# GpSimd weights the later stages' modulation and the output weights during attention instead of VectorE in the own-tile stage

## The edit

The own-tile stage keeps the four `w_in` jobs alone, each with a buffer of its own (two of them lie in the memory that later holds the output weights). In attention GpSimd loads 128 x 512 pieces one at a time into one buffer and multiplies and adds them in two instructions. Eight steps "mod" are put into TensorE's plan at the tiles in places 3 to 10 of the order; VectorE adds the bias to their results. The loads of constants into `KT` and `KC` are issued at earlier tiles.

```diff
     cols, modcol, banks, ident, ones = m.cols, m.modcol, m.banks, m.ident, m.ones
-    NB, NU, NS, NR = 3, 2, 2, 3
+    NB, NU, NS, NR = 3, 2, 2, 4
     Wown = sb("Wown", [128, 8, 1048], BF16, st)
     BIAS = sb("BIASown", [128, 1048], F32, st)
-    wst = [sb("wring%d" % j, [128, 2048], F32, st) for j in range(NR)]
+    wst = [m.early[:, j * 2048:(j + 1) * 2048] for j in range(2)] + [sb("wring%d" % j, [128, 2048], F32, st)[:] for j in range(2)]
...
-    JOBS = ([("in", j) for j in range(4)] + [("ada", n) for n in range(4)] + [("out", j) for j in range(4)]
-            + [("ada", n) for n in range(4, 16)])
-
-    AT = [[4 + 2 * i, 5 + 2 * i] if i < 4 else [8 + i] for i in range(NOWN)]
-
-    def chunks_of(i):
-        return [JOBS[j][1] for j in AT[i] if JOBS[j][0] == "ada"]
 
...
                 e.dma_start(out=m.mp_scr[i - 1, :, :], in_=mp[b][:]).then_inc(d_st[b], 16)
-            if i == 5:
-
-                e.wait_ge(v_wo, 8)
-                e.dma_start(out=gab[:], in_=m.bada[:, 5120:6144].broadcast_to([128, 1024])).then_inc(d_gab, 16)
-            if i in (6, 9):
-                g = (i - 6) // 3
+            if i in (1, 4):
+                g = (i - 1) // 3
                 a = 64 * (1 - g)
                 e.dma_start(out=m.KT[g][a:a + 64, :].rearrange("p (k n) -> p k n", k=8),
                             in_=m.auxl_d.rearrange("p s n -> p (s n)").unsqueeze(1).broadcast_to([64, 8, 2048])).then_inc(d_aux, 16)
-            if i == 11:
+            if i == 7:
                 e.wait_ge(g_kc, 2)
...
-        e.wait_ge(v_mod, NOWN)
-        e.dma_start(out=m.ga_scr[1:2, :], in_=gab[0:1, :]).then_inc(d_end, 16)
-        e.wait_ge(d_end, 32)
+        e.wait_ge(d_end, 16)
...
     def pool(e):
-        for j, (what, n) in enumerate(JOBS):
-            if j >= NR:
-                last, l = JOBS[j - NR]
-                if last == "in":
-                    e.wait_ge(v_w, 2 * l + 2)
-                    e.wait_ge(v_bi, 2 * l + 2)
-                elif last == "ada":
-                    e.wait_ge(v_acc, 8 * l + 8)
-                else:
-                    e.wait_ge(v_wo, 2 * l + 2)
-            if what == "in":
-                src, k = win_v[:, 2 * n:2 * n + 2, 0:1024], 2
-            elif what == "out":
-                src, k = wout_v[:, 2 * n:2 * n + 2, :], 2
-            else:
-                src, k = wada_v[:, :, 2048 + 256 * n:2304 + 256 * n], 8
-            e.dma_start(out=wst[j % NR][:].rearrange("p (k n) -> p k n", k=k), in_=src).then_inc(d_j[j % NR], 16)
-            if j == NR - 1:
-                for g in range(2):
-                    a = 64 * (1 - g)
-                    e.memset(m.KC[g][a:a + 64, :], 0.0).then_inc(g_kc, 1)
-                    e.wait_ge(g_kc, g + 1)
+        for n in range(NR):
+            e.dma_start(out=wst[n].rearrange("p (k n) -> p k n", k=2), in_=win_v[:, 2 * n:2 * n + 2, 0:1024]).then_inc(d_j[n], 16)
+        for g in range(2):
+            a = 64 * (1 - g)
+            e.memset(m.KC[g][a:a + 64, :], 0.0).then_inc(g_kc, 1)
+            e.wait_ge(g_kc, g + 1)
 
...
-    def pe_mod(e, n):
-
-        e.wait_ge(v_acc, 8 * n + 8)
-        if n >= 1:
-            e.wait_ge(v_mod, n)
-        if n < 4 or n >= 12:
-            mm = e.matmul(banks[7][:, 0:256], lhsT=ones[:], rhs=acc[n % 2][:], start=True, stop=True)
-        else:
-            for h in range(2):
-                mm = e.matmul(banks[7][:, 256 + h:257 + h], lhsT=acc[n % 2][:, h * 128:(h + 1) * 128], rhs=ones[:, 0:1], start=True, stop=True)
-        mm.then_inc(p_mod, 1)
...
-    def add_mod(e, n):
-        e.wait_ge(p_mod, n + 1)
-        if n < 4 or n >= 12:
-            e.wait_ge(d_gab, 16 if n < 4 else 32)
-            c = (n % 4) * 256
-            e.tensor_tensor(out=gab[:, c:c + 256], in0=banks[7][:, 0:256], in1=gab[:, c:c + 256], op=ALU.add).then_inc(v_mod, 1)
-        else:
-            c = 2 * (n - 4)
-            e.tensor_tensor(out=modcol[:, 16 + c:18 + c], in0=banks[7][:, 256:258], in1=bcol2[:, c:c + 2], op=ALU.add).then_inc(v_mod, 1)
...
-    def job(e, j):
-        what, n = JOBS[j]
-        e.wait_ge(d_j[j % NR], 16 * (j // NR + 1))
-        w = wst[j % NR]
-        if what == "in":
-            for h in range(2):
-                k, src = 2 * n + h, w[:, h * 1024:(h + 1) * 1024]
-                e.tensor_scalar(out=Wown[:, k, 0:1024], in0=src, scalar1=cols[:, 24 + k:25 + k], scalar2=None, op0=ALU.mult).then_inc(v_w, 1)
-                weigh(e, BIAS[:, 0:1024], src, modcol[:, k:k + 1], k, v_bi, k).then_inc(v_bi, 1)
-        if what == "ada":
-            if n >= 2:
-                e.wait_ge(p_mod, n - 1)
-            for k in range(8):
-                weigh(e, acc[n % 2][:], w[:, k * 256:(k + 1) * 256], cols[:, k:k + 1], 8 * n + k, v_acc, k).then_inc(v_acc, 1)
-        if what == "out":
-            if n == 0:
-                e.wait_ge(v_mod, 4)
-            for h in range(2):
-                e.tensor_tensor(out=m.Woutb[:, 2 * n + h, :], in0=w[:, h * 1024:(h + 1) * 1024], in1=gab[:], op=ALU.mult).then_inc(v_wo, 1)
+    def weigh_in(e, n):
+
+        e.wait_ge(d_j[n], 16)
+        for h in range(2):
+            k, src = 2 * n + h, wst[n][:, h * 1024:(h + 1) * 1024]
+            e.tensor_scalar(out=Wown[:, k, 0:1024], in0=src, scalar1=cols[:, 24 + k:25 + k], scalar2=None, op0=ALU.mult).then_inc(v_w, 1)
+            weigh(e, BIAS[:, 0:1024], src, modcol[:, k:k + 1], k, v_bi, k).then_inc(v_bi, 1)
 
...
                 add_h(e, i // 4 + 1)
-            if i >= 1:
-                for n in chunks_of(i - 1):
-                    add_mod(e, n)
-            for j in AT[i]:
-                job(e, j)
-        for n in chunks_of(NOWN - 1):
-            add_mod(e, n)
-        e.wait_ge(v_mod, NOWN)
-        e.scalar_tensor_tensor(out=cols[:, 32:40], in0=modcol[:, 24:32], scalar=1.0, in1=cols[:, 16:24], op0=ALU.add, op1=ALU.mult)
...
     Vflat = m.Vsel[:].rearrange("p a g d -> p (a g d)")
+    cols, modcol, ones = m.cols, m.modcol, m.ones
+    wld, acc, gab = sb("wld", [128, 512], F32, st), sb("acc", [128, 512], F32, st), sb("gab", [128, 512], F32, st)
+    bcol2 = sb("bcol2", [128, 16], F32, st)
+    d_w, d_gab, d_ga = sem("at_d_w"), sem("at_d_gab"), sem("at_d_ga")
...
+        if what == "mod":
+            return [0.15] * 4 if 2 <= n < 6 else [0.45] * 2
...
+        return {"head": 1.5, "topk": 3.2, "outT": 3.6, "mixT": 0.9, "mod": 0.9}[what]
...
+    MOD0 = 3
...
+                if MOD0 <= k < MOD0 + 8:
+                    steps.append(("mod", k, k - MOD0))
...
+            if k in (MOD0 + 6, MOD0 + 7):
+                h = k - MOD0 - 6
+                e.wait_ge(f_rel, FI["mod", MOD0 + 6 + h, 6 + h] + 1)
+                e.dma_start(out=m.ga_scr[1:2, h * 512:(h + 1) * 512], in_=gab[0:1, :]).then_inc(d_ga, 16)
...
+        e.wait_ge(d_ga, 32)
...
+    def pe_mod(e, n, j):
+
+        if j == 0:
+            e.wait_ge(g_acc, 8 * n + 8)
+        o = bank(n % 2)
+        if 2 <= n < 6:
+            return e.matmul(o[:, j:j + 1], lhsT=acc[:, j * 128:(j + 1) * 128], rhs=ones[:, 0:1], start=True, stop=True)
+        return e.matmul(o[:, j * 256:(j + 1) * 256], lhsT=ones[:], rhs=acc[:, j * 256:(j + 1) * 256], start=True, stop=True)
...
+        if what == "mod":
+            mm = pe_mod(e, n, j)
...
+    def pool_bias(e, n):
+        col = 2048 + 512 * n
+        e.dma_start(out=gab[:], in_=m.bada[:, col:col + 512].broadcast_to([128, 512])).then_inc(d_gab, 16)
+
+    def pool_mod(e, n):
+
+        for k in range(8):
+            if n + k > 0:
+                e.wait_ge(g_acc, 8 * n + k)
+            if n in (1, 2) and k == 0:
+                e.wait_ge(g_wo, 8 * n)
+            e.dma_start(out=wld[:], in_=m.wada[k * 128:(k + 1) * 128, 2048 + n * 512:2560 + n * 512]).then_inc(d_w, 16)
+            e.wait_ge(d_w, 16 * (8 * n + 8 * min(n, 2) + k + 1))
+            if k == 0:
+                if n >= 1:
+                    e.wait_ge(p_f, FI["mod", MOD0 + n - 1, n - 1] + 1)
+                e.tensor_scalar(out=acc[:], in0=wld[:], scalar1=cols[:, 0:1], scalar2=None, op0=ALU.mult).then_inc(g_acc, 1)
+            else:
+                e.tensor_scalar(out=wld[:], in0=wld[:], scalar1=cols[:, k:k + 1], scalar2=None, op0=ALU.mult).then_inc(g_mul, 1)
+                e.wait_ge(g_mul, 7 * n + k)
+                e.tensor_tensor(out=acc[:], in0=wld[:], in1=acc[:], op=ALU.add).then_inc(g_acc, 1)
+
+    def pool_out(e, hf):
+
+        for k in range(8):
+            e.wait_ge(g_acc, 8 * hf + 8)
+            if 8 * hf + k > 0:
+                e.wait_ge(g_wo, 8 * hf + k)
+            e.dma_start(out=wld[:], in_=m.w_out[k * 128:(k + 1) * 128, hf * 512:(hf + 1) * 512]).then_inc(d_w, 16)
+            e.wait_ge(d_w, 16 * (16 * hf + 8 + k + 1))
+            if k == 0:
+                e.wait_ge(f_rel, FI["mod", MOD0 + hf, hf] + 1)
+            e.tensor_tensor(out=m.Woutb[:, k, hf * 512:(hf + 1) * 512], in0=wld[:], in1=gab[:], op=ALU.mult).then_inc(g_wo, 1)
+
     def pool(e):
         e.memset(mb[:], 0.0).then_inc(g_z, 1)
```

(53 more changed lines are left out.)

## The computation

```python
mod = c @ w_ada[l] + b_ada[l]
sh1, sc1, ga1, sh2, sc2, ga2 = [m[:, None, :] for m in jnp.split(mod, 6, axis=-1)]
h = rms_norm(x, norm1_g[l]) * (1.0 + sc1) + sh1
...
x = x + ga1 * hybrid_mixer(h, w_in[l], w_pool[l], pool_scale[l], q_gain[l], kc_gain[l],
                           ks_gain[l], kw_gain[l], cmp_k, cmp_v, w_out[l])
h = rms_norm(x, norm2_g[l]) * (1.0 + sc2) + sh2
x = x + ga2 * (jnp.square(jax.nn.relu(h @ w_ff1[l])) @ w_ff2[l])
```

## Where the time went without the edit

| | |
|---|---|
| median of 3 runs | 3083.44 us |
| the profiled execution's own time | 3087.4 us |
| its span on the slowest core | 3086.3 us |
| TensorE (PE) busy | 2582.5 us, 84% |
| VectorE (DVE) busy | 1317.1 us, 43% |
| ScalarE (ACT) busy | 1767.3 us, 57% |
| GpSimd (POOL) busy | 170.8 us, 6% |
| HBM read | 194.34 MB |

### One profiled run, no edit

One profiled execution on the slowest core, in us unless ns is written; L12 is line 12 of the kernel. 1 busy time (PEld: TensorE's weight loads), 2 busy tenths in 40 slices (PEclk: granted clock), 3 DMA queues, 4 the chain that ended last, 5 costly groups with the idle time before them and its releaser, 6 DMA issues. The chain is left out here.

```text
span 3086.3 us, 48679 instructions; the slowest of 8 cores (3073.0 to 3086.3 us)
## 1 busy us (share of the span) xinstructions
PE 2582.5 (84%) x14676; PEld 1189.1 (39%) x14676; DVE 1317.1 (43%) x2884; ACT 1767.3 (57%) x2563; POOL 170.8 (6%) x168
## 2 busy tenths in 40 slices
PE   6597778878488469999999999999898568999999
PEld 2254444444245223444434443444333234333333
DVE  1355454454376541313213222333344435666665
ACT  0465655555211159999999999999886313111111
POOL 0000000000110100000000000000000011112110
PEclk8688898888778689999999999999999789999999
DMA  5844444444367301101011000000000072212202
GB/s 151 173 126 109 117 106 111 111 108 109 93 191 219 88 3 26 24 4 26 1 24 23 3 22 22 20 18 18 20 16 22 15 197 78 52 42 68 45 12 110
DMA packets 149452, 210.29 MB, mean 68 GB/s; under 512 B 73330, under 2 KB 106610, under 8 KB 148883
## 3 DMA queue, kind: packets, MB, share of 16 engines
q1 hardware_dynamic: 131252, 164.02, 20.1%
q0 software_dynamic: 17952, 43.15, 6.0%
HBM read 194.34 MB, written 25.45 MB: 71 GB/s over the span
## 5 line engine op out<-in xcount | busy, mean ns | idle before, releaser
L1695 ACT ACTIVATE PT<-bk 128x1024 bf16<-128x1024 f32 x1168 | 1137.7, 1024 | 154.6 <-PE bk L1563 95.2
L1563 PE MATMUL bk<-MQ,KT 128*128 128x512 bf16 x2176 | 654.9, 381 | 24.9 <-DVE MQ L1788 16.1
L1582 PE MATMUL bk<-PT,Vsel 128*128 128x512 bf16 x2176 | 641.1, 378 | 11.0 <-DVE osb L1731 8.5
L1582 PEld LDWEIGHTS bk<-PT,Vsel 128*128 128x128 bf16 x2176 | 207.7, 97 | 281.7 <-issue 42.0
L1998 ACT ACTIVATE rst<-bk 128x512 f32<-128x512 f32 x128 | 76.3, 597 | 411.3 <-PE bk L1947 376.6
L1563 PEld LDWEIGHTS bk<-MQ,KT 128*128 128x128 bf16 x2176 | 163.2, 97 | 261.0 <-issue 211.0
L1962 PE MATMUL bk<-W2b,hid 128*128 128x512 bf16 x1024 | 241.5, 378 | 20.4 <-DVE x L2067 17.4
L1747 DVE TENSOR_SCALAR rsc<-bk 128x1 f32<-128x1 f32 x128 | 19.9, 156 | 543.0 <-PE bk L1605 543.0
L1947 PE MATMUL bk<-hT,W1b 128*128 128x512 bf16 x1024 | 225.5, 379 | 11.3 <-ACT rst L1998 7.5
L476 PE MATMUL bk<-Wkv,xT 128*128 128x512 bf16 (+1 forms) x1024 | 226.4, 370 | 0.0
L2067 DVE TENSOR_TENSOR x<-bk,x 128x512 f32<-128x512 f32 x256 | 176.4, 691 | 79.4 <-PE bk L1962 62.1
(11 more groups left out here) (214 smaller groups left out, 2953.9 us busy)
## 6 DMA issues: line engine op xcount, KB each, us to landing
Woutb<-xr SPq DMA_DIRECT2D x128, 512.0 KB, 4.3
wring<-w_ada POOLq DMA_DIRECT2D x16, 1024.0 KB, 8.3
w2st<-w_ff SPq DMA_DIRECT2D x32, 512.0 KB, 4.5
W1b<-w_ff POOLq DMA_DIRECT2D x8, 1024.0 KB, 9.0
x<-xr SPq DMA_DIRECT2D x16, 512.0 KB, 5.8
out<-x SPq DMA_DIRECT2D x16, 512.0 KB, 2.7
Woutb<-w_ada SPq DMA_DIRECT2D x2, 2048.0 KB, 15.7
wst<-w_ada SPq DMA_DIRECT2D x2, 2048.0 KB, 18.6
```

What stands on the lines that cost most here:

```text
L1563: mm = e.matmul(o, lhsT=lk, rhs=MQ[p][g][:, s_ // 16, :], start=True, stop=(mk is None))
L1582: mm = e.matmul(OB[g], lhsT=lv, rhs=PT[n % NPT][:, g * 512:(g + 1) * 512], start=(idx == 0), stop=(idx == nb - 1))
L1695: e.activation(out=PT[n % NPT][:], in_=SC[n % 2][:], func=AF.Exp).then_inc(a_e, 1)
```

## On the chip

The changed kernel took 3075.12 us, the median of 20 runs (3057.93 to 3208.82); the kernel before took 3085.12 us, also the median of 20 (3080.53 to 3252.99). It is faster by more than its uncertainty and far from 2%.

A forecast was written before the change was run, and what follows sets the result against it. The prediction took VectorE, shared between tiles and weight jobs, to limit the own-tile stage, and nearly full ScalarE and TensorE to limit attention. It summed 3083 - 41 + 5 to about 3047 us, range 3028 to 3072.

The forecast's parts named there:

- The 41 us that were to be removed: Own-tile stage: 28 us from the tiles up to 1000.22, 5 from the last tiles, about 8 behind the last output.
- 33 us in the tiles: Own-tile stage: 13 tiles in some 110 us instead of about 138, giving 28 us; the last tiles give 5 more.
- the rows that the forecast quoted: Profile rows of the own-tile stage: TensorE busy 14.10 of 20 us at clock 0.83, read as VectorE shared with weight jobs.
- An undisturbed tile: Own-tile stage: 8.42 us from one projection to the next before; estimated at 8.0 us on TensorE alone.
- The weight job behind the last tile: After the last tile's output (1033.58) VectorE does the last weight job until 1042.65; about 8 us of that go.
- the charge of 5 us for attention: Attention: eight small TensorE steps, some 5 us of TensorE, fitted into a plan with few gaps; 5 us added.
- GpSimd kept up: Attention: load, multiply and add some 6.5 us; tightest stretch 94 us against tiles of 109 to 117 blocks; TensorE rarely waits.
- the 1270 that were estimated: GpSimd in attention: about 1270 ns for a 128x512 instruction, from 2540 ns for 128x1024.
- The strongest rival: Attention: GpSimd's chain twice as long, TensorE waits at two or three tiles, about 90 us each; slower by over 2%: 0.05.

## Review

### Why the forecast was right in direction and wrong in size

**The main cause of the gain.** The kernel is 0.54% faster because the own-tile stage lost VectorE's weighting, the 16 MB of modulation loads and TensorE's sums of the products: from its first projection to its last it fell from 172.4 to 140.4 us. With all later costs left out as well (no added steps and no GpSimd work in attention), the kernel was 1.26% (39 us, 95% interval 33 to 45) faster than before.

**The 41 us that were to be removed came out near the right size, but by luck.** The forecast put them all on VectorE's jobs: 33 us in the tiles and 8 behind the last one. The tiles gave 32.0 us, but not for that reason. With seven of eight weighting instructions taken out of the modulation jobs and all loads kept, the stage took 170.0 us and the kernel was as fast as before (ratio 0.9989, 0.9974 to 1.0003). With the loads cut to an eighth and all weighting kept it took 159.5 us and gained 0.35%. The two tiles that carried two modulation jobs each were long by VectorE (17.2 and 14.3 us, 9.5 each without the weighting), the two near a 2 MB table load by DMA (17.2 and 13.2 us, 9.7 and 8.4 with small loads); where VectorE alone was made lighter these two got worse (19.5 and 18.6 us), with one more of the 1 MB weight loads in flight at each table load. Some 6.6 of the 32.0 us belong to neither suspect alone; TensorE's sums, 8.7 us of its time in this stretch, are among them, and no kernel took these out alone. The clue to the loads was in the rows that the forecast quoted: the stretch with TensorE at 14.10 of 20 us had a DMA share of 1.03. It was read as VectorE's.

**An undisturbed tile** was forecast at 8.0 us on TensorE; it took 7.59, since one of TensorE's sums per tile went as well. The weight job behind the last tile was forecast to give 8 us back and gave 3.9: from the last output copy to the first instruction of the next stage it was 10.75 us (1033.58 to 1044.33) and is 6.81 us (991.27 to 998.08), since the gates' sigmoid and their store, issued at 994.32, come behind that copy anyway. Attention started 40.7 us earlier in the profiled execution, which looks like the forecast, but 4.2 us of that lie ahead of the first projection, where nothing was changed.

**The step that failed is the charge of 5 us for attention.** The forecast counted eight small steps, some 5 us of TensorE, as fitted into a plan with few gaps, and nothing for GpSimd's work beside it. Measured, attention grew by 9.8 us (1346.8 to 1356.6, mean of the cores). With the steps kept and GpSimd's work removed it was 1357.2; with GpSimd's work kept and the steps removed it was 1347.3. So the steps cost it, twice the charge. Two things went wrong: the steps are longer than was counted (TensorE's own busy time grew by 9.0 us on core 5, not 5), and none of it was hidden, although TensorE was idle for over 100 us of attention. By the times of the whole kernel the steps cost 12 us and GpSimd's work 5, together 17 where 5 were charged. How an added step delays the rest was seen at one place: a step stood behind VectorE's copy out of the same bank, and ScalarE, 1206 of 1360 us busy in this stage, then waited 0.77 us for the next score matmul. That the other microseconds come about in the same way is not shown; 2.1 of them fall into a tile that holds no step.

**GpSimd kept up, as forecast.** A 256 KB load landed in 3.04 us (median; 3 were assumed), and in the chain that weights the modulation most rounds of load, multiplication and addition took 6.6 to 6.8 us, where 6.5 were forecast. The multiplication took 1560 ns; the 1270 that were estimated from 2540 ns for a two-operand product of the double size held for the two-operand instructions (1260 and 1263). GpSimd waited for TensorE, and no wait the other way round is in the trace. The strongest rival, a chain twice as slow at 3150 us, didn't occur.

**What remains.** 3047 us was forecast, and the gain is about 17 us (12 to 21) where 36 were expected. Of the missing 19 us, 5 to 7 are the steps' excess over the 5 us, 3 to 5 GpSimd's work (about 2 ahead of attention and at most 1.3 in it by the traces, 5 by the times), and about 2 the removed part (39 in place of 41). Some 5 to 9 us stay unexplained. The 5 us for GpSimd's work are not shown by the times: the intervals of the kernels with and without it overlap (0.9858 to 0.9925 and 0.9854 to 0.9893). The changed kernel with its tables loaded later, which does all the work too, gained 22 us (14 to 29) against the kernel before on its own chip, just what the account 39 - 12 - 5 gives; so part of the rest may be scatter between runs and chips; that is not shown. The profiled executions alone would mislead: the mean of their cores fell by 28.7 us, but the one of the changed kernel was a good one (mean of its cores 3051.8 us, against 3056.7 over the 12 executions that the ratio uses). The range of 3028 to 3072 us was 3 us too low for the median of all runs, 3075.12; the ratio alone would put the changed kernel at about 3068 us, inside it. What was missed is the size of the gain, less than half of the forecast.

### What to carry to other kernels

When a stage shows a busy engine and a full DMA side by side, take each away alone before crediting one: here neither alone gave more than 0.35% of the whole, and both, with TensorE's sums, gave 1.26%. Lightening the engine that paces a ring of loads lets the ring run further ahead, and whoever shares the DMA engines can pay for it: here a tile's 256 KB behind a 2 MB table took 22.4 to 29.5 us in place of 19.0 to 25.0. A small step put into the fixed order of a nearly full stage cost here at least its whole time on the ordered engine, although that engine had idle time; count its real length there, and look at who holds its bank.

### What was not expected of the hardware

- The same load of 256 KB took 2.6 us with little else in flight. Behind a 2 MB table load it took 12.9 to 15.8 us over the cores, 19.0 to 25.0 us with one 1 MB weight load in flight as well, and 22.4 to 29.5 us with two.
- GpSimd's 128x512 float32 multiplication by a column (1560 ns) was slower than its two-operand addition of the same size (1260 ns), although it reads less.
- GpSimd busy for 220.47 us, with most of its 80 loads of 256 KB, beside a nearly full ScalarE and TensorE moved attention by 1.3 us at most (1346.0 to 1347.3, within the spread of the cores).
- A 5.90 us wait of TensorE was followed by eight matmuls in 3.57 us in place of 1.89, at the lower of its two clock levels (0.50 granted).
